# Attention: the value products of both key heads in the two column halves of the array, their sums on VectorE and GpSimd, and a new order of work

## The chip, the cores and the metric

The kernel runs on one core of a Trainium2 chip. The metric is the device time of one execution in microseconds (us), taken from repeated runs. The engines are TensorE (PE in the profile, its weight loads PEld), VectorE (DVE), ScalarE (ACT), GpSimd (POOL) and SyncE (SP, which issues nearly all transfers). Each takes its own instructions strictly in program order, and they meet through semaphores.

## The reference

Two layers, each run for 2048 prompt positions and for 32 new positions behind a cache of 2048. One input projection feeds sparse softmax attention, two linear recurrences and their gates; an output projection and the residual follow. The change touches the attention alone. Its core, shortened, is:

```
sc   = where(admissible, sum_h w_h * relu(qi_h . ki), -inf)      # the index scores
idx  = top_k(sc, 256)                                            # the keys that a query may see
p    = softmax(logits of q with the chosen keys / 8)             # 8 query heads, 2 key heads, 4 queries to a key
o    = p @ v_chosen                                              # 64 values a head
ya   = o * silu(ag)
out  = x + concat(ya, yb, yc) @ w_out
```

The kernel gathers nothing. It finds for each query the threshold of the 256th score and gives every other key a logit of -30000, so that its probability is zero; `o` and the sum of the probabilities then run over all keys.

## The kernel before, in words

Each layer has a recurrent half (projections and both recurrences) and an attention half, `attention_half` from line 1074. The two halves are separate blocks: the next begins when every engine has ended the one before. Only the attention half is changed, apart from names of semaphores.

The attention half works on 17 query blocks in the order `BLOCKS` (line 106): 16 prompt blocks of T = 128 queries, block b with (b + 1) x 128 keys, and the sample block `NB` of T = 32 queries with 2080 keys. In what follows j is the place in that order. A block passes these steps.

- Index scores, for the 15 blocks with more than 256 keys: PE `idx` (lines 1509, 1510), ACT `relu` (1619), DVE `accumulate` (1798, 1801) into an f32 tile of scores in SBUF.
- The search of the threshold: 24 rounds of ACT `count` (1648, a pass over all keys of the block) and POOL `bisect` (two small instructions, 1705 and 1708), each of which waits for the other. Two searches (`chain` 0 and 1) can run side by side.
- DVE `mask` (1819 to 1848) makes the row of zeros and -30000 out of scores and threshold.
- The largest logit of each query and head: PE `qk` (1496), DVE `running_max` (1737) and `max`, POOL `max_diagonal` (1694), PE `max_row` (1518), DVE `row_copy` (1756).
- The main steps, one for each block of 128 keys and each key head: PE `logits` with keys in the partitions and 4 heads x T queries in the columns (1536, 1537, 1539), ACT `exp` into one of three buffers `pt` (1628), PE `values` (1554). All key blocks of key head 0 come first and then those of head 1 (`steps`, line 1162). `values` multiplies f32 probabilities by 65 columns: 64 values and a constant, so that row 64 of the accumulator is the sum of the probabilities. There is one accumulator bank `PV`, and each head's first product waits until ACT `out_copy` (1636) has taken the other's result away.
- The end of a block, on one bank `X`: for each key head PE `out_turn` (1567, four transposes) and DVE `normalise` (1764 to 1769: reciprocal of the sums, gate times reciprocal, times result); then PE `y_turn` (1578), ACT `y_high` (1656), DVE `y_low` (1775), PE `project` (1592 to 1594, 24 matmuls of 512 columns for each half of the output), DVE `residual` (1783) and the store. The gate tile `yt` and the residual tile `xr` have two buffers each, loaded by SP.

The order on every engine is written at build time by `plan` (line 1202). Each piece of work is a job with an engine, a cost, what it needs and a wish (a due time in units of blocks, as `j - 1.07`). Again and again `plan` takes, over all engines, the ready job that can start first; on one engine the smallest `start + urge * wish` wins (line 1322). The costs and wishes serve for this order alone; on the chip an engine takes the next instruction of its list and waits where its semaphores are not yet there. Three banks `AX` are handed round in the order of `idx`, `qk` and `max_row`.

## Time and profile before

| | |
|---|---|
| median of 3 runs | 3765.65 us (3765.6 to 3765.91) |
| profiled execution, span from first to last instruction | 3764.6 us |
| PE busy | 3496.1 us (93%) |
| DVE busy | 2624.7 us (70%) |
| ACT busy | 2299.6 us (61%) |
| POOL busy | 976.8 us (26%) |
| mean granted TensorE clock | 0.966 of 2.4 GHz |

The page gives the span of the profiled execution and no other time of it; the runs lie some 1 us above that span. The shares are means over halves of very different kinds. A PE busy time counts the way through the array too, so that matmuls in a row overlap in the records; what one of them costs is read from start to start.

### The profile page before, as it was taken

What the parts mean: (1) busy time and instruction counts of PE and PEld (TensorE: products, weight loads), DVE (VectorE), ACT (ScalarE), POOL (GpSimd) and SP (SyncE); (2) the same over time, 40 slices, a digit from 0 to 9 for tenths busy, and PEclk for the clock granted to TensorE, in tenths of its full rate; (3) what the DMA queues carried; (4) which work ended last, traced back from release to release, by engine and by line L of the source; (5) the groups of instructions that cost most, each with busy time, mean ns of one, the idle gap of its engine ahead of it and who ended that gap; (6) DMA issues with size and microseconds to landing.
All of it is one profiled execution on the core that took longest, in us unless ns stands there. A gap on an engine that the chain in (4) does not pass through costs nothing. (4 is left out here: it accounts for less than half of the span.)

```text
span 3764.6 us, 56941 instructions
## 1 busy us (share of the span) xinstructions
PE 3496.1 (93%) x17512; PEld 1667.6 (44%) x17620; DVE 2624.7 (70%) x6163; ACT 2299.6 (61%) x4386; POOL 976.8 (26%) x1742
## 2 busy tenths in 40 slices
PE   5999999997799999999989999999968999989998
PEld 2555555553233333333445555555523333333344
DVE  7777777776777787766346766666667877868562
ACT  6343433344889999987323333333367999998962
POOL 0001111113754443334001100000146544433330
PEclk8999999998799999999999999999978999999999
DMA  5322222225211110000141111111143111000101
GB/s 198 89 84 84 78 80 82 73 62 142 87 59 41 33 34 28 27 20 28 68 190 32 36 39 37 40 38 40 47 129 95 44 37 36 31 25 25 34 19 37
DMA packets 174156, 226.62 MB, mean 60 GB/s; under 512 B 77542, under 2 KB 114150, under 8 KB 172139
## 3 DMA queue, kind: packets, MB, share of 16 engines
q1 hardware_dynamic: 171882, 220.01, 19.1%
q0 software_dynamic: 1408, 3.96, 0.3%
q8 instruction: 83, 1.36, 0.2%
q14 instruction: 143, 1.16, 0.1%
q10 hardware_dynamic: 640, 0.13, 0.0%
HBM read 146.63 MB, written 77.39 MB: 60 GB/s over the span
## 5 line engine op out<-in xcount | busy, mean ns | idle before, releaser
L504 PE MATMUL PJ<-arena,hTh 128*128 128x512 f16 (+2 forms) x2176 | 809.5, 372 | 17.0 <-DVE arena L1039 17.0
L505 PE MATMUL PJ<-arena,hTh 128*128 128x512 f16 (+2 forms) x2176 | 808.6, 372 | 0.0
L1648 ACT ACTIVATE arena<-arena 128x384 bf16<-128x384 f32 (+9 forms) x480 | 659.0, 1377 | 89.2 <-POOL arena L1708 78.1
L507 PE MATMUL PJ<-arena,hTl 128*128 128x512 f16 (+3 forms) x1904 | 703.0, 369 | 0.0
L1554 PE MATMUL PV<-pt,arena 128*65 128x512 f32 x1088 | 562.3, 603 | 47.8 <-ACT pt L1628 27.3
L1705 POOL TENSOR_SCALAR arena<-arena 128x1 f32<-128x1 f32 (+1 forms) x720 | 290.7, 404 | 939.4 <-ACT arena L1648 936.5
L1628 ACT ACTIVATE pt<-LG 128x512 f32<-128x512 f32 (+1 forms) x612 | 347.1, 589 | 137.3 <-PE LG L1539 93.7
L1708 POOL TENSOR_SCALAR arena<-arena 128x1 f32<-128x1 f32 (+1 forms) x720 | 397.5, 552 | 75.6
L1619 ACT ACTIVATE arena<-AX 128x512 f32<-128x512 f32 (+5 forms) x688 | 346.3, 588 | 46.7 <-PE AX L1510 38.4
L1648 ACT ACTIVATE arena<-sc,arena 128x896 bf16<-128x896 f32 (+4 forms) x240 | 331.5, 1381 | 40.8 <-POOL arena L1708 38.7
L1801 DVE SCALAR_TENSOR_TENSOR arena<-arena 128x512 f32<-128x512 f32 (+5 forms) x406 | 266.5, 693 | 80.4 <-ACT arena L1619 72.6
L504 PEld LDWEIGHTS PJ<-arena,hTh 128*128 128x128 f16 (+1 forms) x2176 | 213.7, 98 | 238.1 <-issue 15.0
L1737 DVE CUSTOM_DVE_ANT_0 junkb<-AX,mneg 128x512 bf16<-128x512 f32 (+3 forms) x480 | 262.2, 606 | 69.1 <-PE AX L1496 41.0
L505 PEld LDWEIGHTS PJ<-arena,hTh 128*128 128x128 f16 (+1 forms) x2176 | 213.8, 98 | 214.4 <-issue 4.9
L1509 PE MATMUL AX<-arena 128*128 128x512 f16 (+5 forms) x688 | 255.4, 376 | 56.7 <-ACT arena L1619 35.3
L759 POOL TENSOR_TENSOR rsx<-ssx,mhalf 128x1 f32<-128x1 f32 x34 | 19.0, 559 | 1004.1 <-DVE ssx L1022 1004.1
L507 PEld LDWEIGHTS PJ<-arena,hTl 128*128 128x128 f16 (+1 forms) x1904 | 186.7, 98 | 205.6 <-issue 2.9
L1510 PE MATMUL AX<-arena 128*128 128x512 f16 (+5 forms) x688 | 251.9, 372 | 0.0
L1496 PE MATMUL AX<-arena 128*128 128x512 f16 (+3 forms) x640 | 191.1, 367 | 50.3 <-ACT arena L1619 31.7
L1536 PE MATMUL LG<-arena 128*128 128x512 f16 x544 | 210.2, 386 | 7.9 <-ACT pt L1628 4.0
L1592 PE MATMUL X<-arena,yTh 128*128 128x512 f16 (+1 forms) x544 | 208.7, 384 | 9.4 <-DVE yTl L1775 7.2
L1554 PEld LDWEIGHTS PV<-pt,arena 128*65 128x65 f32 x1088 | 142.2, 139 | 164.2 <-ACT pt L1628 50.2
(279 smaller groups left out, 6067.7 us busy)
## 6 DMA issues: line engine op xcount, KB each, us to landing
yt<-y_d SPq DMA_DIRECT2D x32, 512.0 KB, 3.6
out<-xr SPq DMA_DIRECT2D x32, 512.0 KB, 2.6
w_stage<-in SPq DMA_DIRECT2D x28, 512.0 KB, 4.1
w_d<-w_stage SPq DMA_DIRECT2D x56, 256.0 KB, 2.3
arena<-w_d SPq DMA_DIRECT2D x14, 1024.0 KB, 11.2
arena<-in SPq DMA_DIRECT2D x36, 256.0 KB, 5.6
x<-in SPq DMA_DIRECT2D x16, 512.0 KB, 4.5
y_d<-ga SPq DMA_DIRECT2D x32, 256.0 KB, 2.0
```

What stands on the lines that cost most here:

```text
L504: mm(out, hTh[:, par, c, 0:T], weights(g, c, wh), start=(c == 0), stop=False)
L505: mm(out, hTh[:, par, c, 0:T], weights(g, c, wl), start=False, stop=False)
L507: last = mm(out, hTl[:, par, c, 0:T], weights(g, c, wh), start=False, stop=(c == DC - 1))
L1509: mm(ps[0:T, 0:wd], q, keys[c][2][0][:, c0:c0 + wd], start=True, stop=False)
L1554: mm(PV[0:HD + 1, 0:4 * T], va[c][0:kw, k0 // P, kv, :], pt[0:kw, (n - 1) % 3, 0:4 * T], start=(k0 == 0), stop=(k0 + kw == keys_of(j)[1])) ...
L1619: A(rl[0:T, (n - 1) % 3, 0:wd], ax_bank("idx", j, k)[0:T, 0:wd], ACT.Relu).then_inc(s["relu_ok"], 1)
L1628: A(pt[0:kw, (n - 1) % 3, 0:4 * T], LG[(n - 1) % 3][0:kw, 0:4 * T], ACT.Exp, scale=HD ** -0.5).then_inc(s["exp_ok"], 1)
L1648: A(signs[p][0:T, 0:W], sc[u % 3][0:T, 0:W], ACT.Sign, scale=-1.0, bias=small[u % 3]["mid"][0:T, :], accum_out=small[u % 3]["cnta"][0:T, : ...
L1705: G.tensor_scalar(v["dlt"], v["cnta"], float(W - 2 * K), stp[0:T, u % 3, i:i + 1], ALU.is_le, ALU.mult).then_inc(s[f"dlt_ok{p}"], 1)
L1708: G.tensor_scalar(v["mid"], v["mid"], v["dlt"], stp[0:T, u % 3, i + 1:i + 2], ALU.add, ALU.subtract).then_inc(s[f"mid_ok{p}"], 1)
L1737: V.tensor_tensor_reduce(out=junk[0:T, n % 2, 0:wd], in0=ax_bank("qk", j, k)[0:T, 0:wd], in1=mneg[j % 3][0:T, c0:c0 + wd], scale=1.0, scal ...
L1801: V.scalar_tensor_tensor(out=o, in0=src, scalar=w1, in1=o, op0=ALU.mult, op1=ALU.add).then_inc(s["acc_ok"], 1)
```

## The change

- Main steps come in pairs: the key blocks are the outer loop and the two key heads the inner (`steps`), and `values` now handles a pair. Head 0 writes rows 0 to 63 of `PV` and head 1 rows 64 to 127, with 64 weight columns each, in pieces of 256 moving columns that alternate between the heads. The constant column is gone.
- The sums of the probabilities: the first pair of a block is written by `exp` into new accumulators `psum` (two buffers, by j); each later pair goes to `pt` (four buffers, two pairs) and is added on, head 0 by DVE (`add_even`), head 1 by POOL (`add_odd`). Behind the last pair PE `sums` turns the accumulators into 8 columns of sums with 8 one-column f32 matmuls in an `AX` bank, and DVE `invert` takes the reciprocal.
- `exp` of a later pair waits for the product and the sum of the pair two before it. `out_copy`, `out_turn` and `normalise` run once a block, on 128 rows.
- `yt` and `xr` have one buffer each: the load for block j waits for `y_turn` and for the store of block j - 1.
- The order of the blocks, the wishes and the urges of all jobs have new numbers.

The diff, cut to its core (the wishes in the other jobs are replaced one for one by entries of `WISH`):

```diff
+WISH = {"idx0": -3.183, "idx1": -4.988, "bracket": -4.455, "count0": -2.489, "count1": -0.768, "mask": 7.141, "qk0": -0.971, "qk1": -1.546, "max": -0.397, "diag": 0.064, "max_row": -16.197, "row_copy": 0.131, "logits": 0.392, "values": 0.409, "add": 1.031, "sums": -0.265, "invert": -8.503, "out_copy": -6.302, "out_turn": -5.286, "normalise": 0.032, "y_turn": 0.939, "y_high": -0.779, "y_low": -2.585, "project": 2.459, "residual": 2.343, "relu": -0.145, "acc": 2.339, "rmax": 1.146}
+ADDS = ("DVE", "POOL")
+URGE = {"SP": 0, "PE": 2, "ACT": 0, "POOL": 2494, "DVE": 63}
+ORDER = [1, 0, 2, 4, 12, 14, 13, 15, 9, 5, 10, 8, 11, 3, 6, 7, 16]
...
-    BLOCKS = [1, 2, 0, 4, 6, 7, 8, 10, 9, 12, 11, 14, 15, 13, NB, 3, 5]
+    BLOCKS = [min(b, NB) for b in ORDER]
...
-            yt, xr = sb("yt", [P, 2, D]), sb("xr", [P, 2, D])
-            pt = sb("pt", [P, 3, 512])
-            oT = sb("oT", [P, 2, 512])
+            yt, xr = sb("yt", [P, D]), sb("xr", [P, D])
+            pt = sb("pt", [P, 4, 512])
+            psum = sb("psum", [P, 2, 2, 512])
+            oT = sb("oT", [P, 512])
...
-                return [(k0, kw, kv) for kv in range(2) for k0, kw in key_blocks(keys_of(j)[1])]
+                return [(k0, kw, kv) for k0, kw in key_blocks(keys_of(j)[1]) for kv in range(2)]
...
+                kw, kv, T = steps(j)[i][1], steps(j)[i][2], queries(j)
+                if i < 2:
+                    return psum[0:kw, j % 2, kv, 0:4 * T]
+                return pt[0:kw, 2 * (later_of[j, i // 2] % 2) + kv, 0:4 * T]
 
             items = [("w", n, h) for n in range(DC) for h in range(D // PIECE)]
...
-                        job("ACT", "exp", j, i, 3.33 * T + 60, wish + 1e-5, ("logits", j, i),
-                            *([("values",) + main[-3]] if len(main) >= 3 else []))
-                        before_first = [("out_copy", j - (kv == 0), 1 - kv)] if k0 == 0 and (j or kv) else []
-                        job("PE", "values", j, i, 7.0 * T + 60, j + (i + 1) / n, ("exp", j, i), ("load_v", c, 0), *before_first)
+                        r = i // 2
+                        if r == 0:
+                            free = [("sums", j - 2, 0)] if j >= 2 else []
+                        else:
+                            q = later_of[j, r]
+                            free = [("values",) + later_pairs[q - 2], (f"add{kv}",) + later_pairs[q - 2]] if q >= 2 else []
+                        job("ACT", "exp", j, i, 3.33 * T + 60, wish + 1e-5, ("logits", j, i), *free)
                         main.append((j, i))
...
+                        if r:
+                            job(ADDS[kv], f"add{kv}", j, r, (4.16, 8.4)[ADDS[kv] == "POOL"] * T + 150, wish + WISH["add"] / n, ("exp", j, i),
+                                *([("values", j, 0)] if r == 1 else [(f"add{kv}", j, r - 1)]))
+                        if kv:
+                            job("PE", "values", j, r, 8.4 * T + 60, j + WISH["values"] + (i + 1) / n, ("exp", j, i - 1), ("exp", j, i), ("load_v", c, 0),
+                                *([("out_copy", j - 1, 0)] if r == 0 and j else []))
+                    last = n_pairs(j) - 1
+                    job("PE", "sums", j, 0, 8.0 * T + 660, j + WISH["sums"], *([(f"add{kv}", j, last) for kv in range(2)] if last else [("exp", j, 0), ("exp", j, 1)]))
+                    uses_bank["sums", j, 0] = ("invert", j, 0)
...
-                urge = {"SP": 0, "PE": 0, "ACT": 142, "POOL": 203, "DVE": 420}
...
-                                if pick is None or (start + urge[e] * wish, wish) < pick[:2]:
-                                    pick = (start + urge[e] * wish, wish, kind, name, cost, start)
...
-                    if j >= 2:
-                        sp.wait_ge(s["yX_ok"], 2 * (j - 1))
-                    go(yt[0:T, j % 2, :], y_d[seq[j], 0:T, :], f"b_y{j % 2}")
+                    if j >= 1:
+                        sp.wait_ge(s["yX_ok"], 2 * j)
+                    go(yt[0:T, :], y_d[seq[j], 0:T, :], "b_y")
...
-                    if j >= 2:
-                        sp.wait_ge(s[f"b_st{j % 2}"], 16 * (j // 2))
-                    go(xr[0:T, j % 2, :], rows_in(l, r0, T), f"b_x{j % 2}")
+                    if j >= 1:
+                        sp.wait_ge(s["b_st"], 16 * j)
...
-                def values(j, i):
...
-                    k0, kw, kv = steps(j)[i]
-                    n = before(j, n_main) + i + 1
...
-                    if k0 == 0 and (j or kv):
-                        pe.wait_ge(s["oT_ok"], 2 * j + kv)
-                    pe.wait_ge(s["exp_ok"], n)
-                    mm(PV[0:HD + 1, 0:4 * T], va[c][0:kw, k0 // P, kv, :], pt[0:kw, (n - 1) % 3, 0:4 * T],
-                       start=(k0 == 0), stop=(k0 + kw == keys_of(j)[1])).then_inc(s["pv_ok"], 1)
...
+                    if r == 0 and j:
+                        pe.wait_ge(s["oT_ok"], j)
+                    pe.wait_ge(s["exp_ok"], before(j, n_main) + 2 * r + 2)
+                    half = min(4 * T, 256)
+                    for n0 in range(0, 4 * T, half):
+                        for kv in range(2):
+                            last = mm(PV[kv * HD:(kv + 1) * HD, n0:n0 + half], va[c][0:kw, k0 // P, kv, :],
+                                      probabilities(j, 2 * r + kv)[:, n0:n0 + half], start=(r == 0 and n0 == 0),
+                                      stop=(k0 + kw == keys_of(j)[1] and n0 + half == 4 * T))
+                    last.then_inc(s["pv_ok"], 1)
...
+                def sums(j, _):
...
+                        pe.wait_ge(s["exp_ok"], before(j + 1, n_main))
+                    for kv in range(2 if n_pairs(j) > 1 else 0):
+                        pe.wait_ge(s[f"add_ok{kv}"], later_of[j, n_pairs(j) - 1] + 1)
+                    out = take_bank("sums", j, 0)
+                    for h in range(8):
+                        last = mm(out[0:T, h:h + 1], psum[:, j % 2, h // GRP, (h % GRP) * T:(h % GRP + 1) * T], sum_scale[:],
+                                  start=True, stop=True)
+                    last.then_inc(s["sum_ok"], 1)
...
                     for p in range(4):
-                        last = nc.tensor.transpose(X[0:T, p * P:p * P + HD + 1],
-                                                   oT[0:HD + 1, kv, p * T:(p + 1) * T], ident[0:HD + 1, 0:HD + 1])
+                        last = nc.tensor.transpose(X[0:T, p * P:(p + 1) * P], oT[:, p * T:(p + 1) * T], ident[:])
...
-                    if n > 3:
-                        act.wait_ge(s["pv_ok"], n - 3)
-                    A(pt[0:kw, (n - 1) % 3, 0:4 * T], LG[(n - 1) % 3][0:kw, 0:4 * T], ACT.Exp,
-                      scale=HD ** -0.5).then_inc(s["exp_ok"], 1)
-
-                def out_copy(j, kv):
+                    if i < 2:
+                        if j >= 2:
+                            act.wait_ge(s["sum_ok"], j - 1)
+                    elif later_of[j, i // 2] >= 2:
+                        q = later_of[j, i // 2] - 2
+                        j2, r2 = later_pairs[q]
+                        act.wait_ge(s["pv_ok"], before(j2, n_pairs) + r2 + 1)
+                        act.wait_ge(s[f"add_ok{i % 2}"], q + 1)
+                    A(probabilities(j, i), LG[(n - 1) % 3][0:kw, 0:4 * T], ACT.Exp, scale=HD ** -0.5).then_inc(s["exp_ok"], 1)
+
+                def out_copy(j, _):
...
+                        act.wait_ge(s["oX_ok"], j)
+                    act.wait_ge(s["pv_ok"], before(j + 1, n_pairs))
+                    A(oT[:, 0:4 * T], PV[:, 0:4 * T], ACT.Copy).then_inc(s["oT_ok"], 1)
...
+                def add_odd(j, r):
+
+                    i = 2 * r + 1
+                    q, p = later_of[j, r], probabilities(j, i)
+                    total = psum[0:steps(j)[i][1], j % 2, 1, 0:4 * queries(j)]
+                    pool.wait_ge(s["exp_ok"], before(j, n_main) + i + 1)
+                    if r == 1:
+                        pool.wait_ge(s["pv_ok"], before(j, n_pairs) + 1)
+                    else:
+                        pool.wait_ge(s["add_ok1"], q)
+                    G.tensor_tensor(total, total, p, ALU.add).then_inc(s["add_ok1"], 1)
...
-                def normalise(j, kv):
...
-                    dve.wait_ge(s["oX_ok"], 2 * j + kv + 1)
-                    step(V.reciprocal(rs[0:T, 4 * kv:4 * kv + 4], x3[:, :, HD]))
-                    if kv == 0:
-                        dve.wait_ge(s[f"b_y{j % 2}"], 16 * (j // 2 + 1))
-                    y = yt[0:T, j % 2, 256 * kv:256 * kv + 256].rearrange("p (h d) -> p h d", h=4)
-                    step(V.tensor_tensor(y, y, rs[0:T, 4 * kv:4 * kv + 4].unsqueeze(2).broadcast_to([T, 4, HD]), ALU.mult))
-                    V.tensor_tensor(y, y, x3[:, :, 0:HD], ALU.mult).then_inc(s["on_ok"], 1)
...
+                def add_even(j, r):
...
+                    dve.wait_ge(s["exp_ok"], before(j, n_main) + i + 1)
+                    if r == 1:
+                        dve.wait_ge(s["pv_ok"], before(j, n_pairs) + 1)
+                    else:
+                        dve.wait_ge(s["add_ok0"], q)
+                    V.tensor_tensor(total, total, p, ALU.add).then_inc(s["add_ok0"], 1)
...
+                def invert(j, _):
...
+                    V.reciprocal(rs[0:T, :], ax_bank("sums", j, 0)[0:T, 0:8]).then_inc(s["on_ok"], 1)
+
+                def normalise(j, _):
...
+                    dve.wait_ge(s["on_ok"], 2 * j + 1)
+                    dve.wait_ge(s["b_y"], 16 * (j + 1))
+                    y = yt[0:T, 0:512]
+                    y3 = y.rearrange("p (h d) -> p h d", h=8)
+                    step(V.tensor_tensor(y3, y3, rs[0:T, :].unsqueeze(2).broadcast_to([T, 8, HD]), ALU.mult))
+                    dve.wait_ge(s["oX_ok"], j + 1)
+                    y4 = y.rearrange("p (k h d) -> p k h d", k=2, h=GRP)
+                    x4 = X[0:T, :].rearrange("p (h k d) -> p k h d", h=GRP, k=2)
+                    V.tensor_tensor(y4, y4, x4, ALU.mult).then_inc(s["on_ok"], 1)
```

## Rows read from the trace of the kernel before

**Rows 1.** Busy time of stretches: start:end, length, engines (instructions), clock, DMA.
```profile
core 0: us, PE busy (x) PEld busy (x) DVE busy (x) ACT busy (x) POOL busy (x), PEclk, DMA share, GB/s
896.40:1806.00 909.60, 817.44 (x3231) 321.30 (x3281) 662.47 (x1481) 803.92 (x1409) 393.19 (x766) 0.94 0.16 48
1806.00:1905.70 99.70, 89.54 (x417) 41.12 (x420) 31.23 (x80) 21.23 (x46) 2.58 (x3) 0.96 0.22 82
2755.90:3665.00 909.10, 815.73 (x3236) 321.27 (x3286) 662.33 (x1481) 803.77 (x1409) 395.59 (x768) 0.95 0.16 48
3665.00:3764.60 99.60, 89.86 (x412) 41.18 (x415) 31.24 (x80) 21.19 (x45) 1.90 (x1) 0.95 0.10 35
```

**Rows 2.** Costliest groups: instructions, busy us, mean ns, idle before, what ended it.
```profile
L1648 ACT ACTIVATE arena<-arena 128x384 bf16<-128x384 f32 (+9 forms) x480 | 659.0, 1377 | 89.2 <-POOL arena L1708 78.1
...
L1628 ACT ACTIVATE pt<-LG 128x512 f32<-128x512 f32 (+1 forms) x612 | 347.1, 589 | 137.3 <-PE LG L1539 93.7
L1619 ACT ACTIVATE arena<-AX 128x512 f32<-128x512 f32 (+5 forms) x688 | 346.3, 588 | 46.7 <-PE AX L1510 38.4
L1648 ACT ACTIVATE arena<-sc,arena 128x896 bf16<-128x896 f32 (+4 forms) x240 | 331.5, 1381 | 40.8 <-POOL arena L1708 38.7
```

**Rows 3.** Line 1554, `values`: durations in ns, least, median, most; PE's idle time before it.
```profile
L1554 PE MATMUL PV<-pt,arena x1088: 590/592/1117, 920.3 to 3738.6; 128*65 128x512 f32 x182
...
  ACT pt L1628: 77.5, 81
  ACT oT L1636: 42.3, 27
```

**Rows 4.** Timeline of PE, one main step: start us, us, engine, line, operation.
```profile
1783.60 0.38 PE L1539 MATMUL LG<-identb,mneg 128*128 128x512 bf16 x1
1783.82 1.02 PE L1554 MATMUL PV<-pt,arena 128*65 128x512 f32 x2
1784.67 0.38 PE L1536 MATMUL LG<-arena 128*128 128x512 f16 x1
```

**Rows 5.** Timeline of PE, recurrent half: f32 matmuls on the array's two row halves.
```profile
285.27 0.37 PE L557 MATMUL ATT<-cqkT 64*128 64x128 f32 x1
285.27 0.37 PE L557 MATMUL TR<-cqkT 64*128 64x128 f32 x1
285.48 0.27 PE L557 MATMUL ATT<-cqkT 64*128 64x128 f32 x1
285.49 0.27 PE L557 MATMUL TR<-cqkT 64*128 64x128 f32 x1
285.59 0.27 PE L557 MATMUL ATT<-cqkT 64*128 64x128 f32 x1
...
285.70 0.27 PE L557 MATMUL ATT<-cqkT 64*128 64x128 f32 x1
...
285.91 0.39 PE L504 MATMUL PJ<-arena,hTh 128*128 128x512 f16 x1
```

**Rows 6.** Timeline of PE, recurrent half: short f32 matmuls behind 128-column weights.
```profile
291.99 1.00 PE L587 MATMUL OU<-cv,attr 128*128 128x64 f32 x8
292.83 0.66 PE L591 MATMUL OU<-cv,cks 128*128 128x128 f32 x4
```

**Rows 7.** Lines 1685, 1783, 1801, 1636: durations in ns, least, median, most.
```profile
L1685 POOL TENSOR_TENSOR arena<-x,arena x8: 1155/1161/1211, 999.5 to 2874.9; 128x512 f16<-128x512 f32 x8
...
L1783 DVE SCALAR_TENSOR_TENSOR xr<-X,xr x68: 678/691/692, 999.4 to 3760.9; 128x512 f32<-128x512 f32 x64, 32x512 f32<-32x512 f32 x4
...
L1801 DVE SCALAR_TENSOR_TENSOR sc<-arena,sc x196: 470/746/2300, 931.1 to 3583.3; 128x512 f32<-128x512 f32 x140, 128x384 f32<-128x384 f32 x28, 128x256 f32<-128x256 f32 x28
...
L1636 ACT ACTIVATE oT<-PV x68: 263/593/834, 926.2 to 3739.3; 65x512 f32<-65x512 f32 x64, 65x128 f32<-65x128 f32 x4
```

**Rows 8.** Line 1708, the second instruction of `bisect`: durations; who waited for it.
```profile
L1708 POOL TENSOR_SCALAR arena<-arena x720: 370/382/4171, 906.7 to 3664.5; 128x1 f32<-128x1 f32 x164, 32x1 f32<-32x1 f32 x16
...
  ACT arena L1648: 116.7, 100
```

**Rows 9.** Timeline of DVE, POOL and ACT, around a `mask`.
```profile
3359.61 4.16 DVE L1843 TENSOR_TENSOR_SCAN arena<-arena,ghi 128x1920 f32<-128x1920 bf16 x1
3359.79 4.17 POOL L1708 TENSOR_SCALAR arena<-arena 128x1 f32<-128x1 f32 x1
...
3363.99 2.00 ACT L1648 ACTIVATE arena<-arena 128x2048 bf16<-128x2048 f32 x1 [3.74 <-POOL arena L1708]
```

**Rows 10.** Transfers: issues, KB each, median us to landing.
```profile
yt<-y_d SPq DMA_DIRECT2D x32, 512.0 KB, 3.6
out<-xr SPq DMA_DIRECT2D x32, 512.0 KB, 2.6
...
xr<-out SPq DMA_DIRECT2D x16, 512.0 KB, 3.5
```

More of the change, by code:

```diff
@@ new lines, in plan @@
+                    job("DVE", "invert", j, 0, 200, j + WISH["invert"], ("sums", j, 0), *([("normalise", j - 1, 0)] if j else []))
+                    job("ACT", "out_copy", j, 0, 3.33 * T + 60, j + WISH["out_copy"], ("values", j, last), *([("out_turn", j - 1, 0)] if j else []))
+                    job("PE", "out_turn", j, 0, 450, j + WISH["out_turn"], ("out_copy", j, 0), *([("residual", j - 1, 1)] if j else []))
+                    job("DVE", "normalise", j, 0, 10.5 * T + 150, j + WISH["normalise"], ("out_turn", j, 0), ("invert", j, 0), ("load_y", j, 0))
@@ L1453, in _ @@
                     does[kind](j, k)
[L1454 to L1455 removed]
+                sp.wait_ge(s["b_st"], 16 * NBLK)
             @block.tensor
@@ L1890, in _ @@
                 step = Steps(dve, lb_step)
-                nc.vector.memset(row[:], 1.0).then_inc(lb_ones, 1)
+                step(nc.vector.memset(row[:], 1.0))
                 dve.wait_ge(lb_in, 32)
```

130 lines of the change are left out of this document (69 added, 61 removed).

## The prediction

> **What bounds the kernel now.** First the slices of the page: PE is full in both recurrent halves and below that only in the attention halves. So I cut the attention halves, 896.4 to 1905.7 us and 2755.9 to 3764.6 us, into a main part that ends with the last `count` on ACT, and a tail [rows 1]. The two main parts together are 1818.7 us, with PE busy 1633.2 (90%), ACT 1607.7 (88%), DVE 1324.8 (73%) and POOL 788.8 (43%). The two tails are 199.3 us, with PE at 179.4 (90%) and ACT at 42.4. The other 1746.6 us of the span are not touched.
>
> So the tails hang on PE alone, and the main parts on PE and ACT together, both near nine tenths. What each waits for is the second view [rows 2]. ACT is idle for 211 us of the main parts; 116.8 of these end with a `bisect` of POOL, before a `count`. Most of the other 94 end with a PE result: all over, 93.7 us before `exp` and 38.4 before `relu`. PE in turn is idle before `values` for 77.5 us until an `exp`, and for 42.3 until `out_copy` frees the one bank [rows 3]. DVE and POOL set nothing now, except through `bisect`.
>
> **The change part by part.** The sums are made against the profiled span, 3764.6 us; the median of the runs is 1.05 above it, and I add 1 at the end.
>
> *Value products (PE).* `values` has 1088 full instructions, two passes for each of 544 steps [rows 3]. From start to start a step costs 1784.67 - 1783.82 = 0.85 us [rows 4], so a pair now costs 1.70. The new pair has four matmuls of 256 columns, 8 passes of 0.85 / 4 = 0.21 us. Nothing in the trace uses column halves; the nearest rows are row halves in the same f32 [rows 5]. There two matmuls start 0.00 to 0.01 us apart, and the next two 0.11 us later, so two halves do run side by side. At the entry the distance is 0.21 instead of 0.11, and at the exit again (285.70 to 285.91): 0.10 at each end. The bounds for a pair are 4 x 0.21 = 0.85 (full overlap, free ends) and 1.70 + 0.20 = 1.90 (no overlap). I take 0.85 + 0.20 = 1.05, by the rows nearest in kind. That saves 0.65 x 272 = 177 us; the bounds are -231 and +54. The steps of the sample block are a quarter as long and left at nothing.
>
> By the Trainium skill, "TensorEngine Tiling (Array Packing)", section Tiling Modes, tiles run in parallel, but a change of the tiling mode drains the engine. The second half speaks against a change that switches at every pair; the 0.10 us at each end agrees with it for row halves, and no run here shows column halves. With the page's factor of two and no drain the pair would be 0.85.
>
> *Sums (PE).* Eight f32 matmuls with 128-column weights are 16 passes. With short moving data such a pass takes (292.83 - 291.99) / 8 = 0.105 us [rows 6], so a block costs 1.7 us and 34 blocks 58. The bounds are nothing, if these loads hide behind other matmuls, and twice that. `out_turn` has four transposes instead of eight, wider ones; I leave it at nothing. PE net: -177 + 58 = -119 us, in bounds of -231 and +170.
>
> *Adds.* The 16 prompt blocks have 1 + 2 + ... + 16 = 136 key blocks a layer, so 120 later pairs; the sample block has 16 small ones. Over two layers that is 240 full adds and 32 small ones on each engine. On POOL the nearest row is a two-input f32 operation of the same width, 1.16 us; on DVE it is 0.69 for a pass over 512 f32 columns with one input in the accumulator bank, and 0.75 with both in SBUF [rows 7]. So POOL gets 240 x 1.16 = 278 us and DVE 240 x 0.72 = 173; the small ones, a quarter as wide, some 10 each. `normalise` handles the same elements in fewer instructions: nothing. In the main parts DVE then stands at 73% + 173/1819 = 82% and POOL at 43% + 15% = 58%. Their cover is that both have idle time; it is not free time, for two reasons.
>
> The first is the queue: a `bisect` behind an add on POOL waits for that add, and for the `exp` before it. The second is shown by the trace [rows 9]: a `bisect` instruction took 4.17 us beside a 4.16 us DVE scan, where its median is 0.382 [rows 8], and an `accumulate` of DVE has a median of 0.75 us and a maximum of 2.30 [rows 7]. Two-input DVE work and POOL hold each other up, and ACT waited 3.74 us there [rows 9]. Add time of both kinds is 278 + 173 = 451 us, 25% of the main parts. A `bisect` instruction that meets one waits for half of it, 0.58 or 0.36, on average 0.50. That makes 1440 x 0.25 x 0.50 = 180 us of delay over both layers. Today 100 of 720 counts wait visibly for POOL [rows 8]; with the same cover a seventh of the delay shows, 26 us. Without any cover it is 180, and below nothing only if the new order removes waits that exist. I take 30.
>
> By the Trainium skill, "SBUF — State Buffer", section Who interferes with whom, a DVE instruction with two SBUF inputs and a GpSimd instruction that reads SBUF block each other for the whole instruction, whichever comes second. Rows 9 agree to the hundredth of a microsecond. Both new adds are of that kind, so by the rule they can never run beside each other, which speaks against splitting the heads over these two engines.
>
> *ACT.* `out_copy` runs once instead of twice a block: 34 x 0.593 = 20 us less [rows 7]. The new wait of `exp`, for product and add of two pairs before, has `relu` and `count` queued behind it on ACT. A pair comes every 1819 / 306 = 5.9 us, and an add ends 1.2 us after its `exp`, so a late add has some 10 us of slack: nothing. The first product waits for `out_copy` once a block instead of twice: half of the 42.3 us of PE idle time goes, 21.
>
> *Single `yt` and `xr`.* A store and the next load of `xr` take 2.6 + 3.5 us, the load of `yt` 3.6 [rows 10]; blocks follow each other after 1009 / 17 = 59 us on average. Only in the tail, where a half `project`, 24 matmuls of 0.22 us from start to start [rows 4], is all that lies between, does about 1 us show. Behind these waits on SP stand loads for later blocks, due a block or more later: nothing, and a few us where the order is bad. The last block's adds and `sums` lie open at each layer's end, 1.2 + 1.7 us, and the round between two `normalise` steps goes for it: nothing.
>
> *The sum.* PE is relieved of 119 us of work and 21 of waiting, 140 in all. ACT's side of the account is the limit in the main parts: 20 us less work and at most the 94 us of idle time that PE causes, 114, less the 30 of new waits, 84. In the tails PE has 9% of its `values` time, which gives some 10 more. The new order can move this by either sign, and I know no row for it: nothing, kept in the range. So -94 becomes -90 in round numbers: 3764.6 - 90 + 1 = 3676 us. The range of this case alone is 3630 to 3735: all 114 + 20 without new waits, or a third of it.
>
> **The rivals.**
>
> *R1, the order frees more.* If the new order also spares half of the 116.8 us for which ACT waits for `bisect`, the gain is 90 + 58 = 148, and with the new waits of 30 hidden 178: 3588 to 3618, say 3605. For it: these waits stand in stretches where a single search runs, and blocks with many keys now come early. Against it: POOL and DVE are fuller.
>
> *R2, the search pays for the adds (slower).* The place is the pair `bisect` and `count`. POOL's list is strictly in order, each add waits there for an `exp`, and all of the 180 us shows on ACT. Without new waits the gain is 90 + 30 = 120, so the time is 3765.6 - 120 + 180 = 3826, say 3825. It decides from the point where the new waits reach 120 us, that is, where the idle time before line 1648 rises from 130 to 250 us. For it: rows 9, and only 14% of the counts wait today, so the cover could be just used up. Against it: ACT has other jobs between two counts.
>
> *R3, the halves do not run side by side.* Then PE gets 54 + 58 = 112 us more and, at the 90% that it has, nearly all of that shows (0.9), plus the 30: 3765.6 + 131 = 3897. For it: no row shows column halves. Against it: rows 5.
>
> *R4, nothing measurable comes out:* relief and new waits cancel, 3758 to 3773.
>
> **How the numbers follow.** A difference of 0.2% (7.5 us) is what a measurement of this kernel can tell from none. Chances: the forecast 0.58, R1 0.13, R2 0.18, R3 0.05, R4 0.06. Faster: 0.58 + 0.13 = 0.71; within 0.2%: 0.06; slower: 0.18 + 0.05 = 0.23. The range runs from 3605 (half of R1 left out) to 3810 (R3 and half of R2 left out), which leaves out 0.06 + 0.14.
>
> **What would show it.** Value products: two passes in different halves that start within 0.02 us, pairs of 0.9 to 1.2 us; 1.7 or more is R3. Sums: 16 passes in 1.5 to 2 us. Adds: POOL 1.16 us and DVE 0.7 at the median, with maxima near 2. Waits: the idle time before `count` (line 1648 now) at 130 to 180 us for the forecast, under 90 for R1, over 250 for R2; PE's busy share of the attention halves lower, ACT's higher, with ACT the fullest engine of the main parts. The forecast is wrong if the recurrent halves change by more than 5 us, if `exp` waits for adds on ACT, or if PE still is the fullest engine of the main parts.

## The result: 3823.13 us, 1.5% slower

The changed kernel takes 3823.13 us at the median (3816.34 to 3827.69, 4 runs), the kernel before 3765.62 (3765.24 to 3765.91) beside it on the same chip. The ratio is 1.015, with a 95% interval of 1.0135 to 1.0164. The forecast was 3676, its range 3605 to 3810: the sign was wrong and the time lies outside. It is within 2 us of rival R2's 3825, but R2's mechanism, that the search alone pays for the adds, gives only part of it, as the waits below show. Line numbers are now those of the changed kernel: `values` 1586, `sums` 1602, `relu` 1664, `exp` 1679, `count` 1698, `bisect` 1754 and 1757, POOL's add 1770, DVE's add 1830, `accumulate` 1880 (each tile's first) and 1883.

The span is 3820.0 us. The recurrent halves stayed within 1 us, so the attention halves are cut as in [rows 1], at the last `count`. These are the stretches of the changed kernel, with the columns of [rows 1].

```profile
896.20:1823.00 926.80, 808.04 (x3976) 348.23 (x3975) 766.70 (x1514) 807.21 (x1386) 612.57 (x876) 0.91 0.15 48
1823.00:1935.50 112.50, 96.79 (x474) 42.03 (x471) 55.53 (x131) 19.18 (x52) 18.76 (x26) 0.76 0.18 65
2785.20:3713.00 927.80, 804.19 (x3996) 346.86 (x3997) 770.07 (x1517) 810.66 (x1391) 612.81 (x882) 0.92 0.16 48
3713.00:3820.00 107.00, 91.57 (x454) 39.19 (x452) 53.86 (x129) 15.53 (x47) 16.67 (x23) 0.76 0.06 19
```

The main parts grew by 35.9 us and the tails by 20.2. In the main parts PE fell from 90% to 87%, ACT from 88% to 87%, DVE rose from 73% to 83% and POOL from 43% to 66%. No engine is fuller than PE and ACT were before: the time is in waits, or in instructions that last longer. PE was to be spared 119 us and still is busy 1800.6 us in the two halves, against 1812.6. Its granted clock is lower in these stretches: 0.91 and 0.92 in the main parts, where it was 0.94 and 0.95, and 0.76 in the tails.

The groups of ACT, with the columns of [rows 2]:

```profile
L1698 ACT ACTIVATE arena<-arena 128x1152 bf16<-128x1152 f32 (+9 forms) x480 | 600.4, 1253 | 90.2 <-POOL arena L1757 78.3 <-DVE arena L1899 11.1
L1698 ACT ACTIVATE arena<-sc,arena 128x1664 bf16<-128x1664 f32 (+4 forms) x240 | 380.8, 1587 | 50.6 <-POOL arena L1757 48.5 <-DVE arena L1899 1.3
```

The idle time before `count` is 140.8 us, where it was 130.0; R2 wanted over 250. More was added elsewhere: before `relu`, 76.3 us where it was 46.7 [rows 2], and before `y_high`, nearly all of it in the tails. The groups of `relu` and `y_high` now, and of `y_high` in the kernel before:

```profile
L1664 ACT ACTIVATE arena<-AX 128x512 f32<-128x512 f32 (+5 forms) x688 | 347.1, 556 | 76.3 <-PE AX L1540 35.7 <-DVE arena L1883 15.6 <-DVE arena L1880 11.3
L1706 ACT ACTIVATE yTh<-X 128x512 f16<-128x512 f32 (+1 forms) x68 | 39.7, 584 | 44.7 <-PE X L1623 44.6
```

```profile
L1656 ACT ACTIVATE yTh<-X 128x512 f16<-128x512 f32 (+1 forms) x68 | 43.3, 637 | 16.9 <-PE X L1578 16.9
```

What ended ACT's idle time (us, times), first before `relu` and `exp` now, then before `exp` in the kernel before:

```profile
  PE AX L1540: 35.7, 43
  DVE arena L1883: 15.6, 29
  DVE arena L1880: 11.3, 12
  DVE sc L1883: 5.3, 15
  DVE sc L1880: 4.7, 4
...
  PE LG L1569: 131.1, 107
```

```profile
  PE LG L1539: 93.7, 92
  remote: 39.1, 18
```

`relu` now waits 37 us for `accumulate` on DVE; before, at most the 46.7 - 38.4 = 8 us that were not PE's [rows 2]. Before `exp` nothing grew: the 18 waits put down to "remote" are waits for logits whose last matmul has no record in the trace, so 131.1 us stand against 93.7 + 39.1 = 132.8. Some of PE's own waits lead on to DVE; its `qk` and `idx`, groups as in [rows 2]:

```profile
L1526 PE MATMUL AX<-arena 128*128 128x512 f16 (+3 forms) x640 | 196.9, 366 | 75.3 <-DVE mxt L1798 45.2 <-PEq L191 16.0 <-ACT arena L1664 10.8
...
L1539 PE MATMUL AX<-arena 128*128 128x512 f16 (+5 forms) x688 | 268.5, 394 | 77.6 <-ACT arena L1664 70.0 <-DVE arena L1817 4.4 <-DVE mxt L1798 1.0
```

`qk` waits 45.2 us for a bank that DVE's `running_max` has to free (15.3 before), `idx` 70.0 for one that `relu` has to free (35.3 before), and `relu` waits for DVE. So DVE is late, and some of the waits of ACT and PE stand behind it. The wait of `idx` is 62.7 us even where the adds are cut to one column (below), so most of its rise comes with the rest of the change.

The value products themselves are as predicted. From start to start a pair takes 1702.93 - 1701.91 = 1.02 us; the prediction had 1.05. PE's timeline, columns as in [rows 4]:

```profile
1701.91 1.08 PE L1586 MATMUL PV<-pt,arena 128*64 128x256 f32 x8
1702.93 0.41 PE L1548 MATMUL AX<-md,sel 128*65 128x512 bf16 x1
```

The adds and their neighbours (groups, columns as in [rows 2]):

```profile
L1757 POOL TENSOR_SCALAR arena<-arena 128x1 f32<-128x1 f32 (+1 forms) x720 | 474.9, 660 | 75.6
L1770 POOL TENSOR_TENSOR psum<-psum,pt 128x512 f32<-128x512 f32 (+2 forms) x272 | 352.9, 1298 | 108.9 <-ACT pt L1679 99.0 <-PE PV L1586 8.2
L1754 POOL TENSOR_SCALAR arena<-arena 128x1 f32<-128x1 f32 (+1 forms) x720 | 331.7, 461 | 487.4 <-ACT arena L1698 478.5
...
L1883 DVE SCALAR_TENSOR_TENSOR arena<-arena 128x512 f32<-128x512 f32 (+3 forms) x364 | 267.7, 774 | 31.8 <-ACT arena L1664 24.8 <-DVE arena L1883 0.9
L1830 DVE TENSOR_TENSOR psum<-psum,pt 128x512 f32<-128x512 f32 (+2 forms) x272 | 215.5, 792 | 116.6 <-ACT pt L1679 102.2
L1883 DVE SCALAR_TENSOR_TENSOR sc<-arena,sc 128x512 f32<-128x512 f32 (+4 forms) x238 | 176.1, 775 | 27.1 <-ACT arena L1664 23.0
L1880 DVE TENSOR_SCALAR arena<-arena 128x512 f32<-128x512 f32 (+3 forms) x52 | 42.6, 843 | 7.8 <-ACT arena L1664 7.2 <-issue 0.3
```

The two `bisect` instructions are busy 806.6 us together, the add on DVE has a mean of 792 ns over a median of 692. One place shows why. DVE's and POOL's timelines (start, duration; rows of like instructions are merged):

```profile
1707.63 0.67 DVE L1830 TENSOR_TENSOR psum<-psum,pt 128x512 f32<-128x512 f32 x1
1708.23 4.41 DVE L1883 SCALAR_TENSOR_TENSOR sc<-arena,sc 32x512 f32<-32x512 f32 x5
...
1709.21 1.54 POOL L1770 TENSOR_TENSOR psum<-psum,pt 128x512 f32<-128x512 f32 x1 [2.08 <-ACT pt L1679]
1710.75 0.72 POOL L1754 TENSOR_SCALAR arena<-arena 128x1 f32<-128x1 f32 x1
1711.58 1.76 POOL L1757 TENSOR_SCALAR arena<-arena 128x1 f32<-128x1 f32 x1
```

The middle one of the five `accumulate` instructions, by itself:

```profile
1709.55 1.75 DVE L1883 SCALAR_TENSOR_TENSOR sc<-arena,sc 32x512 f32<-32x512 f32 x1
```

It takes 1.75 us, where the median is 0.74: it begins 0.34 us after POOL's add and ends 0.55 us after it. POOL's add takes 1.54 us instead of 1.27, and the two `bisect` instructions behind it 0.72 and 1.76, where the medians are 0.30 and 0.38.

### The profile page after: what moved, and what is told of

Read it like the earlier page. It is cut to its first block and busy times, and to the rows that moved or that the text cites. A ratio compares the mean times of both kernels' runs of the same rounds, so it can differ in the third digit from the quotient of the medians.

```text
span 3820.0 us, 60974 instructions
## 1 busy us (share of the span) xinstructions
PE 3483.2 (91%) x19116; PEld 1718.8 (45%) x19116; DVE 2884.3 (76%) x6333; ACT 2302.1 (60%) x4352; POOL 1444.7 (38%) x2012
## 3 DMA queue, kind: packets, MB, share of 16 engines
q8 instruction: 94, 1.54, 0.2%
q14 instruction: 149, 1.22, 0.1%
## 5 line engine op out<-in xcount | busy, mean ns | idle before, releaser
L1698 ACT ACTIVATE arena<-arena 128x1152 bf16<-128x1152 f32 (+9 forms) x480 | 600.4, 1253 | 90.2 <-POOL arena L1757 78.3
L1754 POOL TENSOR_SCALAR arena<-arena 128x1 f32<-128x1 f32 (+1 forms) x720 | 331.7, 461 | 487.4 <-ACT arena L1698 478.5
L1757 POOL TENSOR_SCALAR arena<-arena 128x1 f32<-128x1 f32 (+1 forms) x720 | 474.9, 660 | 75.6
L1698 ACT ACTIVATE arena<-sc,arena 128x1664 bf16<-128x1664 f32 (+4 forms) x240 | 380.8, 1587 | 50.6 <-POOL arena L1757 48.5
L1770 POOL TENSOR_TENSOR psum<-psum,pt 128x512 f32<-128x512 f32 (+2 forms) x272 | 352.9, 1298 | 108.9 <-ACT pt L1679 99.0
L1664 ACT ACTIVATE arena<-AX 128x512 f32<-128x512 f32 (+5 forms) x688 | 347.1, 556 | 76.3 <-PE AX L1540 35.7
L1539 PE MATMUL AX<-arena 128*128 128x512 f16 (+5 forms) x688 | 268.5, 394 | 77.6 <-ACT arena L1664 70.0
L1679 ACT ACTIVATE pt<-LG 128x512 f32<-128x512 f32 (+2 forms) x544 | 292.0, 560 | 75.4 <-PE LG L1569 73.4
L1830 DVE TENSOR_TENSOR psum<-psum,pt 128x512 f32<-128x512 f32 (+2 forms) x272 | 215.5, 792 | 116.6 <-ACT pt L1679 102.2
L1883 DVE SCALAR_TENSOR_TENSOR arena<-arena 128x512 f32<-128x512 f32 (+3 forms) x364 | 267.7, 774 | 31.8 <-ACT arena L1664 24.8
L1798 DVE CUSTOM_DVE_ANT_0 junkb<-AX,mneg 128x512 bf16<-128x512 f32 (+5 forms) x512 | 281.8, 600 | 9.8 <-PE AX L1526 8.9
L1586 PE MATMUL PV<-pt,arena 128*64 128x256 f32 x1920 | 273.6, 408 | 7.3 <-ACT pt L1679 7.3
L1526 PE MATMUL AX<-arena 128*128 128x512 f16 (+3 forms) x640 | 196.9, 366 | 75.3 <-DVE mxt L1798 45.2
L1540 PE MATMUL AX<-arena 128*128 128x512 f16 (+5 forms) x688 | 264.7, 390 | 0.0
```

Source lines behind the costliest of these rows:

```text
L1586: last = mm(PV[kv * HD:(kv + 1) * HD, n0:n0 + half], va[c][0:kw, k0 // P, kv, :], probabilities(j, 2 * r + kv)[:, n0:n0 + half], start=(r ...
L1664: A(rl[0:T, (n - 1) % 3, 0:wd], ax_bank("idx", j, k)[0:T, 0:wd], ACT.Relu).then_inc(s["relu_ok"], 1)
L1679: A(probabilities(j, i), LG[(n - 1) % 3][0:kw, 0:4 * T], ACT.Exp, scale=HD ** -0.5).then_inc(s["exp_ok"], 1)
L1698: A(signs[p][0:T, 0:W], sc[u % 3][0:T, 0:W], ACT.Sign, scale=-1.0, bias=small[u % 3]["mid"][0:T, :], accum_out=small[u % 3]["cnta"][0:T, : ...
L1754: G.tensor_scalar(v["dlt"], v["cnta"], float(W - 2 * K), stp[0:T, u % 3, i:i + 1], ALU.is_le, ALU.mult).then_inc(s[f"dlt_ok{p}"], 1)
L1757: G.tensor_scalar(v["mid"], v["mid"], v["dlt"], stp[0:T, u % 3, i + 1:i + 2], ALU.add, ALU.subtract).then_inc(s[f"mid_ok{p}"], 1)
```

## The experiments

Three questions, in the order in which they were asked: is it the order or the adds; which add; and is it the engines' time or their access to the data. "The kernel after" is the changed kernel, and "cost" is against its 3823.13 us.

**Order or adds.** Theory O says that the new order hurts, theory A that the adds do, W that the wishes do. The first two runs undo the order: the block order alone, then the wishes and urges too (with the new jobs put one block later).

```diff
-ORDER = [1, 0, 2, 4, 12, 14, 13, 15, 9, 5, 10, 8, 11, 3, 6, 7, 16]
+ORDER = [1, 2, 0, 4, 6, 7, 8, 10, 9, 12, 11, 14, 15, 13, 16, 3, 5]
```

> The changed kernel with the block order of the kernel before; its wishes and urges stay. Theory O (the new order costs: many-key blocks early leave PE short of work and at half clock, the sample block alone at the end leaves a cold tail): 3700 to 3760 us, tail behind the last count under 100 us a layer with the clock above 0.9. Rival A (the adds cost: DVE and POOL hold each other up and DVE becomes the fullest engine): 3800 to 3840, hardly a change. Rival W (the new wishes and urges cost, not the blocks): 3800 or more.

> The changed kernel with the block order, the wishes and the urges of the kernel before; the new jobs (add, sums, invert) get wishes of one block later. Theory O: as e1, 3700 to 3760. Rival W: well under e1, below 3740. Rival A: 3800 to 3850, since the adds and their waits stay.

Measured: 3887.69 us (ratio to before 1.0328, 1.0311 to 1.0346) and 3919.73 (1.0415, 1.0397 to 1.0432). With the old order in full the change costs 154 us; the new wishes and urges give back 32 of these and the new block order 65. The third run puts the new block order into the kernel before:

```diff
-    BLOCKS = [1, 2, 0, 4, 6, 7, 8, 10, 9, 12, 11, 14, 15, 13, NB, 3, 5]
+    BLOCKS = [1, 0, 2, 4, 12, 14, 13, 15, 9, 5, 10, 8, 11, 3, 6, 7, NB]
```

> The kernel before with the new block order alone, nothing else. Theory O: 3800 to 3840, the 55 us and more come back without any of the other parts. Rival A: 3750 to 3785, within about 0.5% of before.

Measured: 3857.88 us (1.0244, 1.0227 to 1.0261). The same order that is worth 65 us to the one kernel costs the other 93. Taken alone the third run would speak for O; but undoing the order makes the changed kernel slower, by the blocks and by the wishes, so O and W fall for it. A's range was missed as well, in the first three runs. In the first and third run the wishes stayed as they were, so it is not shown whether an order belongs to its kernel or to its wishes. The fourth keeps every instruction, wait and place, and cuts both adds to one column (with the sums left out, the reciprocal becomes a scaling):

```diff
-                    G.tensor_tensor(total, total, p, ALU.add).then_inc(s["add_ok1"], 1)
+                    G.tensor_tensor(total[:, 0:1], total[:, 0:1], p[:, 0:1], ALU.add).then_inc(s["add_ok1"], 1)
...
-                    V.tensor_tensor(total, total, p, ALU.add).then_inc(s["add_ok0"], 1)
+                    V.tensor_tensor(total[:, 0:1], total[:, 0:1], p[:, 0:1], ALU.add).then_inc(s["add_ok0"], 1)
```

> The changed kernel with every add of probabilities cut to one column of 512 on both engines, and the reciprocal of the sums replaced by a scaling, so the sums are left out; every instruction, wait and place in the order stays. Theory O: 3780 to 3815, the adds are hidden for the most part. Rival A: 3640 to 3720, the time of the adds and of what they block comes back, DVE under 75% of the main parts and ACT the fullest engine.

Measured: 3713.84 us (0.9867, 0.9851 to 0.9884). The width of the adds costs 109 us, where the prediction let 30 show. It also prices all the rest of the change: 51 us faster than before, where the prediction had 120. Its groups of `count` and `relu`, which beside those of the kernel after show what the width of the adds does to ACT:

```profile
L1698 ACT ACTIVATE arena<-arena 128x1152 bf16<-128x1152 f32 (+9 forms) x480 | 604.9, 1265 | 65.1 <-POOL arena L1757 57.1 <-DVE arena L1899 7.6
L1664 ACT ACTIVATE arena<-AX 128x512 f32<-128x512 f32 (+5 forms) x688 | 348.3, 576 | 42.5 <-PE AX L1540 30.6 <-DVE arena L1880 4.5 <-DVE sc L1883 2.7
L1698 ACT ACTIVATE arena<-sc,arena 128x1664 bf16<-128x1664 f32 (+4 forms) x240 | 384.4, 1601 | 33.7 <-POOL arena L1757 33.7
```

Here the idle time before `count` is 98.8 us, so the adds make it 42 longer (140.8); the kernel before, with 130.0, hides this, since the rest of the change had freed 31 us there. The idle time before `relu` is 42.5 us, so the adds make it 34 longer (76.3). PE, with the same instructions, is busy 1743.4 us in the attention halves here and 1800.6 in the kernel after, 57 more at a lower granted clock (0.91 and 0.92 in the main parts, here 0.93 and 0.94).

**Which add.** Theory P says POOL's adds, which hold up others, theory V DVE's own time. One add is cut at a time; then both heads are added by one DVE instruction of 1024 columns, with none on POOL (cut to the core: POOL's job goes, and every wait for an add goes by DVE's).

> The changed kernel with only the POOL adds cut to one column; the DVE adds stay whole, and the reciprocal is a scaling as in e4. Both adds together were worth 109 us. Theory P (POOL's adds hold up bisect and the two-input work of DVE): 3735 to 3760, most of the 109. Rival V (it is DVE's own time, DVE being the fullest engine): 3785 to 3810. If the two engines block each other, this run and e6 each give back more than half, and together more than 109.

> The changed kernel with only the DVE adds cut to one column; the POOL adds stay whole, scaling as in e4. Theory P: 3785 to 3810. Rival V: 3730 to 3755, since DVE gets some 190 us back. Blocking of each other: under 3768 in this run and in e5 as well.

```diff
-                    q, p = later_of[j, r], probabilities(j, i)
-                    total = psum[0:steps(j)[i][1], j % 2, 0, 0:4 * queries(j)]
...
+                    q, kw, T = later_of[j, r], steps(j)[2 * r][1], queries(j)
+                    p = pt[0:kw, 2 * (q % 2):2 * (q % 2) + 2, 0:4 * T]
+                    total = psum[0:kw, j % 2, :, 0:4 * T]
```

> The changed kernel with one add of both heads (1024 columns) on DVE in place of the add on each engine; no add on POOL. DVE gets about 0.5 us more a pair (+130 us), POOL loses 350 us, and no add meets a bisect on POOL. Theory P: 3760 to 3800, faster than the changed kernel. Rival V: 3850 to 3900.

Measured: 3746.67 us without POOL's width (0.9957, 0.9941 to 0.9974), so it costs 76; 3768.55 without DVE's (1.0009, 1.0 to 1.0019), so it costs 55, just at the bound of half that was set for blocking. Together that is more than the 109, which fits two engines that hold each other up. All on DVE: 3868.79 (1.0279, 1.0262 to 1.0296), 46 worse than split, in the range of V and not of P. One add takes 1.22 us at the median there. `accumulate` is no longer held up (404.8 us), but `bisect` on POOL is at 838.1 us and the idle time before `count` at 185.0, so here too ACT waits for the search; how much of the 46 us is DVE's own time, as V says, this run does not part. Nor are they the adds' alone, since with one job fewer the order on the engines was planned anew. Splitting was the better of the two.

**Engine time or access.** Theory B says that DVE and POOL block each other at SBUF data, theory Q that the adds stand in the queues. The adds are replaced by work of like length and place that reads less: on POOL two fills, which read nothing; on DVE a max with one input, which writes one column. The edits, cut to their core (with two fills every wait for POOL's signal counts double):

```diff
-                    G.tensor_tensor(total, total, p, ALU.add).then_inc(s["add_ok1"], 1)
+                    G.memset(total, 0.0).then_inc(s["add_ok1"], 1)
+                    pool.wait_ge(s["add_ok1"], 2 * q + 1)
+                    G.memset(total, 0.0).then_inc(s["add_ok1"], 1)
...
-                    V.tensor_tensor(total, total, p, ALU.add).then_inc(s["add_ok0"], 1)
+                    V.tensor_reduce(total[:, 0:1], p, AX_X, ALU.max).then_inc(s["add_ok0"], 1)
```

> The kernel after, but POOL's add of head 1 is two fills of the same 512 columns (they read nothing), so the sums of head 1 are left out (and the reciprocal is a scaling). Same places in the queue, same waits, and about 1 us of POOL time where the add takes 1.27. Theory B (the adds cost by blocking: DVE and POOL cannot both be at SBUF data): nearly the time with POOL's add cut to one column, 3747 us, at most 3760; the longest accumulate instructions on DVE fall, the median of the DVE add too. Theory Q (the adds cost by standing in POOL's and DVE's queues, bisect behind them): nearly the kernel after, 3810 to 3823.

> The kernel after, but DVE's add of head 0 is a max over the same 512 columns with one input and one output column, so the sums of head 0 are left out (and the reciprocal is a scaling). DVE stays about as long at it (0.6 us), with one SBUF input instead of two. Theory B (blocking by two-input DVE work): about the time with DVE's add cut to one column, 3769 us, at most 3785. Theory Q (DVE's own time and queue): nearly the kernel after, 3810 to 3823.

> The kernel after with both replacements: POOL fills instead of adding, DVE takes a one-input max instead of adding; all sums but the first pair's are left out. Engine time, queue places and waits stay about the same, the two-input reads of both adds are gone. Theory B: near the kernel with both adds cut to one column, 3714 us, at most 3740. Theory Q: 3800 to 3823. In between, the share of each is (3823 - t) / 109 for B and the rest for Q.

Measured: 3747.9 us with the fills (0.9956, 0.994 to 0.9973), 3777.21 with the max (1.0034, 1.0024 to 1.0044), 3733.27 with both (0.9913, 0.9897 to 0.993). With fills POOL still works 269 us in those places, against 92 when its add has one column, and the time is the same within 1.2 us: POOL's time costs nothing that these runs can tell, its reads cost 75. On DVE 46 of 55 us go with the second input and the 511 columns not written, which this run does not part; 9 go with its time. With both, 90 of the 109 us are gone, 82%. The fills are a little short (two take 0.99 us at the mean, the add 1.30), but the 177 us of fills over one-column adds had no price. The kernel with both replacements, in its groups:

```profile
L1757 POOL TENSOR_SCALAR arena<-arena 128x1 f32<-128x1 f32 (+1 forms) x720 | 393.0, 546 | 75.6
L1754 POOL TENSOR_SCALAR arena<-arena 128x1 f32<-128x1 f32 (+1 forms) x720 | 317.1, 440 | 552.0 <-ACT arena L1698 543.6
...
L1885 DVE SCALAR_TENSOR_TENSOR arena<-arena 128x512 f32<-128x512 f32 (+3 forms) x364 | 243.4, 704 | 42.3 <-ACT arena L1664 36.3 <-DVE arena L1885 0.5
L1832 DVE TENSOR_REDUCE psum<-pt 128x1 f32<-128x512 f32 (+2 forms) x272 | 173.0, 636 | 114.4 <-ACT pt L1679 101.0 <-PE PV L1586 10.4 <-ACT psum L1679 0.3
L1885 DVE SCALAR_TENSOR_TENSOR sc<-arena,sc 128x512 f32<-128x512 f32 (+4 forms) x238 | 157.3, 694 | 29.1 <-ACT arena L1664 25.0
```

`bisect` is at 710.1 us instead of 806.6, `accumulate` at 400.7 instead of 443.8. The same 500 us from the middle of the first attention half show what that does, first in the kernel before, then after, then with both replacements, then with both adds at one column (columns as in [rows 1]):

```profile
1200.00:1700.00 500.00, 467.50 (x1813) 180.72 (x1842) 370.56 (x795) 464.31 (x722) 181.10 (x344) 0.98 0.09 28
```

```profile
1200.00:1700.00 500.00, 453.79 (x2379) 199.96 (x2378) 439.44 (x873) 429.39 (x752) 352.80 (x487) 0.96 0.10 34
```

```profile
1200.00:1700.00 500.00, 472.65 (x2518) 210.03 (x2558) 433.32 (x918) 458.05 (x826) 308.03 (x602) 0.98 0.11 35
```

```profile
1200.00:1700.00 500.00, 474.17 (x2556) 213.16 (x2599) 393.76 (x926) 464.19 (x838) 241.69 (x523) 0.99 0.10 35
```

DVE is as full with the replacements (87%) as in the kernel after (88%), yet PE and ACT are back at 95% and 92%, where the kernel after has 91% and 86%. In the whole main parts it is 81% against 83%. So most of the cost is not that DVE is full, but that instructions on DVE and POOL take longer than their own time.

**What PE's relief is worth.** In the next run (lines cut at the dots; the flag for the end of a sum moves with it) all pairs but a block's first write both heads into the same column half, so that they can't run beside each other; instructions, waits and order stay.

```diff
-                            last = mm(PV[kv * HD:(kv + 1) * HD, n0:n0 + half], ...
+                            last = mm(PV[(kv if r == 0 else 0) * HD:(kv if r == 0 else 0) * HD + HD, n0:n0 + half], ...
```

> The changed kernel with both heads' products of all pairs but the first of a block in the same column half, so that they can not run side by side (head 1's product lands on top of head 0's). A pair should cost 1.7 us or a little more instead of 1.02, which adds about 0.7 x 240 = 168 us of PE work. Theory that PE still counts for 0.7 of it: 3930 to 3950. Rival, PE is no longer what the attention halves wait for: 3825 to 3870.

Measured: 3908.48 us (1.0381, 1.0364 to 1.0399). PE's timeline of such a pair:

```profile
1708.31 1.94 PE L1586 MATMUL PV<-pt,arena 128*64 128x256 f32 x8
1710.18 0.82 PE L1526 MATMUL AX<-arena 128*128 128x512 f16 x3
```

It takes 1710.18 - 1708.31 = 1.87 us instead of 1.02: the halves do run side by side, and R3 is out. PE is busy 163 us longer and the kernel takes 85 more, so a microsecond of added PE work costs 0.52 here, between the two expectations. The prediction's 140 of relief were to bring 120; that relief is worth what added work costs is assumed, not shown.

**The tails.** The sample block stands last in the new order. It is moved ahead of three blocks:

```diff
-ORDER = [1, 0, 2, 4, 12, 14, 13, 15, 9, 5, 10, 8, 11, 3, 6, 7, 16]
+ORDER = [1, 0, 2, 4, 12, 14, 13, 15, 9, 5, 10, 8, 11, 16, 3, 6, 7]
```

> The kernel after with one change: the sample block stands before blocks 3, 6 and 7 and not at the end of the order; the full computation. If the end of the order costs what the two tails have grown by (112.5 and 107.0 us against 99.7 and 99.6, at a clock of 0.76 against 0.96), 3803 to 3815, with the clock of the tails over 0.9. If the tail is as long with any last block, or the search of the sample block then stands badly in the main part, 3823 or more.

Measured: 3847.5 us (1.0221, 1.0204 to 1.0238). Its first attention half, in main part and tail:

```profile
896.20:1866.90 970.70, 830.89 (x4048) 356.27 (x4106) 777.24 (x1572) 811.80 (x1414) 602.40 (x886) 0.90 0.15 45
1866.90:1948.00 81.10, 67.83 (x338) 31.20 (x338) 35.41 (x72) 14.07 (x24) 13.89 (x11) 0.94 0.26 98
```

The tail is 31 us shorter and its clock back at 0.94, so the lone sample block does make the long tail; but the main part is 44 longer. The second half is like it, with a clock of 0.91 in the tail. The first expectation, that only the tail would move, was wrong. The second fits the time; that the search of the sample block is the reason is not shown. The order as given is the better one.

None of the runs points to a version with all sums that beats both kernels: the replacements leave sums out, all adds on DVE is worse, and sums by PE were not tried.

## Why the prediction was wrong, step by step

The time is 147 us over the forecast. About 79 of these are the adds, 109 us where 30 were counted, and 69 the relief, 51 where 120 were counted.

- **Value products: right.** 1.02 us a pair against 1.05, so 0.68 x 272 = 185 us saved against 177.
- **`out_copy`: right.** 19.9 us of ACT instead of 40.1.
- **`sums`: right.** 1456.37 - 1454.66 = 1.71 us for one block from start to start, 1.7 predicted:

```profile
1454.66 1.84 PE L1602 MATMUL AX<-sum_scale,psum 128*128 128x1 f32 x16
1456.37 0.38 PE L1637 MATMUL X<-arena,yTh 128*128 128x512 f16 x1
```

- **Adds, their own length: nearly right.** The medians are 1.272 us on POOL (1.16 predicted) and 0.692 on DVE (0.72), DVE's main share is 83% (82%), POOL's 66% (58%).
- **Adds, what they do to others: the step that failed.** The prediction put the whole price on `bisect`, 180 us of delay of which 30 show, "with the same cover a seventh". The delay was of about that size, but had two sides. On POOL `bisect` is 806.6 us against 706.0 with one-column adds: 101. On DVE, where the prediction counted nothing, `accumulate` is 443.8 against 399.6 and its first tiles 63.8 against 44.3, and the add 215.5 against 175.1 beside the fills: 104. Together 205 us, and 109 show by the runs with one-column adds, 90 by the replacements: about half and not a seventh. A row that hinted at DVE's side was there: an `accumulate` with a maximum of 2.30 us [rows 7].
- **The cover: wrong.** The share of counts that wait today measured the slack of one loop, and in the kernel before. On that loop the price came out near by luck: against the run with one-column adds the idle time before `count` is 42 us longer, where 30 were counted, but of 101 us of delay and not of 180. What it put at nothing is the way of a late `accumulate`: `relu` has 34 us more idle time by the same comparison. With both replacements `relu` waits 12 us for DVE instead of 37, and the idle time before `count` is 100.3 us instead of 140.8. These are idle times of ACT; how much of the 109 us each link carries is not settled.
- **PE's relief: wrong in size.** The run with one-column adds has 1743.4 us of PE in its attention halves, 69 less than before and not 119, and it gains 51. Pair and `sums` alone make 185 - 34 x 1.71 = 127, so some 58 were given back. The granted clock is lower there, 0.93 and 0.94 in the main parts and 0.77 in the tails against 0.94 to 0.96 [rows 1]; that this is where the 58 went, and that the new order is behind it, is argued, not shown. The prediction also let all of the 94 us go for which ACT waits in the main parts, other than for `bisect`; in this run ACT's idle time there fell from 211 to 152 us, by 59, and 31 of these are before `count`. The run's stretches, with the columns of [rows 1]:

```profile
896.20:1775.10 878.90, 781.50 (x3933) 343.57 (x3994) 657.79 (x1515) 801.97 (x1391) 431.59 (x877) 0.93 0.16 51
1775.10:1879.60 104.50, 90.23 (x453) 38.73 (x452) 46.73 (x132) 16.13 (x48) 8.38 (x23) 0.77 0.18 65
2729.30:3607.50 878.20, 781.35 (x3933) 344.28 (x3996) 659.70 (x1517) 802.67 (x1391) 433.57 (x880) 0.94 0.16 51
3607.50:3711.50 104.00, 90.29 (x453) 38.77 (x452) 46.42 (x129) 15.83 (x47) 8.39 (x23) 0.77 0.06 20
```

- **PE's waits before `values`: misread.** The 77.5 and 42.3 us [rows 3] add the idle time of the weight loads to that of the matmuls, which alone is 27.3 and 17.6. The sum did not rest on them, since ACT's side was its limit.
- **The end of a half: wrong.** The tails are 20 us longer, not 10 shorter. A sample block alone at the end has no other block's work beside it, and the clock there is 0.76.
- **New order at nothing: wrong in both ways.** To the new kernel it is worth 65 us by the blocks and 32 by the wishes and urges; without it the change would have cost 154. The prediction said that it had no row for it.
- **R1** is out: the waits before `count` went up, not down; 31 us of what it hoped for are there only with the adds at one column. **R2** had the time and part of the culprit, but its test, the idle time before `count`, says 140.8 and not 250: the adds put 42 us there and not 180. Its time agreed by luck.
- **The signs named in advance** did not catch the failure. None of the three that were to refute the forecast came: `exp` waits for no add, the recurrent halves are unchanged, and PE (86.9%) is not fuller than ACT (87.2%) in the main parts. The idle time before `count`, 140.8 us, even lies in the 130 to 180 named for the forecast. Only ACT's share spoke against it: it was to rise and fell from 88% to 87%.

The Trainium skill, "SBUF — State Buffer", section Who interferes with whom, is cited in the prediction beside the term of 30 us. Rows 9 agree with it, but not "to the hundredth of a microsecond": the `bisect` began 0.18 us after the scan and ended 0.19 us after it, so that the like lengths are chance. The page's finer statements fit too: a GpSimd instruction that only writes does not contend with two-input DVE work (with fills `accumulate` is at 402.2 us, near the 399.6 of one-column adds, where the kernel after has 443.8), and a reduction on DVE never contends (the max takes 172.8 us beside POOL's adds and 173.0 beside fills).

## What to carry to other kernels

When work moves to DVE and POOL, count for each the two-input instructions on DVE and everything on POOL that reads the same memory (here the one-input first tiles of `accumulate` were lengthened too, 843 ns at the mean against 594 with one-column adds), and put the price of each meeting on both engines, not on the one whose wait is easiest to see. A cover that is read from one loop's waits says nothing on another loop; to test it before building, ask what happens to the fullest engines when the idle engine's instructions last a quarter longer. Measure such a price against a run that has all of the change but this part: the kernel before hid the 42 us before `count`. And price work on one of two co-bound engines well under one for one: added PE work showed at 0.52 here.

## What was not expected of the hardware

- Replacing POOL's two-input add of 512 columns (1.27 us) by 0.99 us of fills on the same data gave 75 us of 3823, as much as taking the add away: what an instruction reads can matter more than how long it runs.
- Products in column halves of the array cost 0.17 us a pair beyond their passes, whether the halves run side by side (1.02 against 0.85 for four passes) or one behind the other (1.87 against 1.70). The products before, over all columns, had no such ends [rows 4]; row halves had two of 0.10 us [rows 5].
